# A two-layer diffusion backbone on Trainium2: smaller overflow blocks in the expert stage, two sweeps for the down product, and weights loaded in wide rows

## What was changed

Overflow blocks hold 64 slots (EXTRA) instead of 128, at most 14 of them instead of 10. Their gate, up and down products use the form that the experts' 64 slots already have, with two column groups (the new functions wide and down), so that they fill half the columns of a bank. In layer 0 the down product first runs all its matmuls with 64 slots and then all those with 32, where before it changed between the two at each of the four steps of the contraction. TensorE turns the hidden rows between the two halves of the next expert's gathered rows, and ScalarE copies the hidden rows out first. The gate and up weights are laid out with rows 8p to 8p+7 of the matrix on partition p, so a partition receives one run of 16 KB and not eight of 2 KB; to match, the gathered rows are turned with columns taken at a stride of 8. The down weights keep their layout. The routing code gets the block and slot numbers with other integer steps.

```diff
...
     (1, "m0", 1): 3, (1, "m1", 1): 1, (1, "m2", 1): 0, (1, "o", 0): 2, (1, "o", 1): 3,
 }
 CAP = (96, 64)
-MORE = 10
+MORE = 14
+EXTRA = 64
 NBLK = NE + MORE
 EXPERT_SLOTS = ((3, 4, 5), (0, 1, 2))
 SCALE = DH ** -0.5
...
                         name = ("eg_mm", "eu_mm", "ed_mm")[j]
                         sp.wait_ge(s[name], e - 1)
                     dst = RING[:, EXPERT_SLOTS[u][j], :].rearrange("p (k n) -> p k n", n=n)
-                    sp.dma_start(dst, w[l, e, :, :].rearrange("(k p) n -> p k n", p=P)).then_inc(s[f"wl{3 * u + j}"], 16)
+                    form = "(p k) n -> p k n" if j < 2 else "(k p) n -> p k n"
+                    sp.dma_start(dst, w[l, e, :, :].rearrange(form, p=P)).then_inc(s[f"wl{3 * u + j}"], 16)
 
                 sp.wait_ge(s["y_mm"], c0["y_mm"] + 2 * len(active(l)))
                 expert_part(0, 0)
...
                         with sp.If(b < nblk):
                             e = sp.value_load(meta[0:1, bass.ds(b, 1)], min_val=0, max_val=NE - 1)
                             for j, w in enumerate(("w_gate", "w_up", "w_down")):
-                                src = a[w][l, bass.ds(e, 1), :, :].rearrange("o (k p) n -> p (o k) n", p=P)
+                                form = "o (p k) n -> p (o k) n" if j < 2 else "o (k p) n -> p (o k) n"
+                                src = a[w][l, bass.ds(e, 1), :, :].rearrange(form, p=P)
                                 dst = RING[:, EXPERT_SLOTS[u][j], :].rearrange("p (k n) -> p k n", n=FE if j < 2 else D)
                                 sp.wait_ge(s[("eg_mm", "eu_mm", "ed_mm")[j]], b + NE - 1)
                                 sp.dma_start(dst, src).then_inc(s[f"wl{3 * u + j}"], 16)
...
                         pe.wait_ge(s[f"xg_ev{half}"], e)
                     for k in range(4):
                         c = 4 * half + k
-                        mm = pe.transpose(bank[half][:, k * C:(k + 1) * C], xg[0:C, u, c * P:(c + 1) * P], ident[0:C, 0:C])
+                        x = xg[0:C, u, :].rearrange("p (i k) -> p k i", k=KD)[:, c, :]
+                        mm = pe.transpose(bank[half][:, k * C:(k + 1) * C], x, ident[0:C, 0:C])
                     mm.then_inc(s[f"xg_mm{half}"], 1)
+
+                def wide(bk, u, w, c):
+
+                    for k in range(KD):
+                        for q in range(2):
+                            mm = pe.matmul(bk[64 * q:64 * q + 64, 0:256], xT[:, u, k * c:k * c + 64], w[:, k, 256 * q:256 * q + 256],
+                                           start=k == 0, stop=k == KD - 1)
+                    return mm
+
+                def down(u, w):
+
+                    for k in range(KF):
+                        x = heT[:, u, (k % 2) * P + 64 * (k // 2):(k % 2) * P + 64 * (k // 2) + 64]
+                        for q in range(2):
+                            mm = pe.matmul(bank[5][64 * q:64 * q + 64, :], x, w[:, k, 512 * q:512 * q + 512],
+                                           start=k == 0, stop=k == KF - 1)
+                    return mm
 
                 def first(e, j):
                     bk, u, (done, count) = bank[2 + j], e % 2, (("e_silu", e), ("e_he", e))[j]
                     if e:
                         pe.wait_ge(s[done], count)
                     w = weights(e, j)
-                    for k in range(KD):
-                        for q in range(2):
-                            mm = pe.matmul(bk[64 * q:64 * q + 64, 0:256], xT[:, u, k * C:k * C + 64], w[:, k, 256 * q:256 * q + 256],
-                                           start=k == 0, stop=k == KD - 1)
+                    mm = wide(bk, u, w, C)
                     for k in range(KD if C > 64 else 0):
                         for q in range(4):
                             mm = pe.matmul(bk[32 * q:32 * q + 32, 256:384], xT[:, u, k * C + 64:k * C + 96], w[:, k, 128 * q:128 * q + 128],
...
                         if C > 64:
                             pe.wait_ge(s["ed_ev1"], e)
                     w = weights(e, 2)
-                    for k in range(KF):
-                        x = heT[:, u, (k % 2) * P + 64 * (k // 2):(k % 2) * P + 64 * (k // 2) + 64]
-                        for q in range(2):
-                            mm = pe.matmul(bank[5][64 * q:64 * q + 64, :], x, w[:, k, 512 * q:512 * q + 512],
-                                           start=k == 0, stop=k == KF - 1)
-                        if C > 64:
+                    mm = down(u, w)
+                    if C > 64:
+                        for k in range(KF):
                             x = heT[:, u, 2 * P + 32 * k:2 * P + 32 * k + 32]
                             for q in range(4):
                                 mm = pe.matmul(bank[6][32 * q:32 * q + 32, 0:256], x, w[:, k, 256 * q:256 * q + 256],
...
                     first(e, 1)
                     if e < NE - 1:
                         gather_turn(e + 1, 0)
+                    turn_hidden(e)
+                    if e < NE - 1:
                         gather_turn(e + 1, 1)
-                    turn_hidden(e)
                     second(e)
 
                 nblk = pe.value_load(meta[0:1, MORE:MORE + 1], min_val=0, max_val=MORE)
                 def turn(half, u):
 
                     for k in range(4 * half, 4 * half + 4):
-                        mm = pe.transpose(bank[half][:, (k % 4) * P:(k % 4 + 1) * P], xg[:, u, k * P:(k + 1) * P], ident)
+                        x = xg[0:EXTRA, u, :].rearrange("p (i k) -> p k i", k=KD)[:, k, :]
+                        mm = pe.transpose(bank[half][:, (k % 4) * EXTRA:(k % 4 + 1) * EXTRA], x, ident[0:EXTRA, 0:EXTRA])
                     mm.then_inc(s[f"xg_mm{half}"], 1)
 
                 pe.wait_ge(s["xgl0"], 16 * (NE // 2 + 1))
...
                             pe.wait_ge(s["xg_ev1"], b + NE + 1)
                             pe.wait_ge(s["e_he"], b + NE)
                             pe.wait_ge(s[f"wl{3 * u}"], (i + 1) * 16 + 8 * NE)
-                            for k in range(KD):
-                                mm = pe.matmul(bank[2][:, :], xT[:, u, k * P:(k + 1) * P], wg[:, k, :], start=k == 0, stop=k == KD - 1)
-                            mm.then_inc(s["eg_mm"], 1)
+                            wide(bank[2], u, wg, EXTRA).then_inc(s["eg_mm"], 1)
+                            pe.wait_ge(s[f"xgl{1 - u}"], (i + 1 + u) * 16 + 8 * NE)
                             pe.wait_ge(s[f"wl{3 * u + 1}"], (i + 1) * 16 + 8 * NE)
-                            for k in range(KD):
-                                mm = pe.matmul(bank[3][:, :], xT[:, u, k * P:(k + 1) * P], wu[:, k, :], start=k == 0, stop=k == KD - 1)
-                            mm.then_inc(s["eu_mm"], 1)
-
-
-                            pe.wait_ge(s[f"xgl{1 - u}"], (i + 1 + u) * 16 + 8 * NE)
+                            wide(bank[3], u, wu, EXTRA).then_inc(s["eu_mm"], 1)
+
+
                             turn(0, 1 - u)
 
                             pe.wait_ge(s["e_he"], b + NE + 1)
                             pe.wait_ge(s["ht_ev"], b + NE)
-                            for k in range(KF):
+                            for k in range(2):
                                 mm = pe.transpose(bank[4][:, k * P:(k + 1) * P], he[:, u, k * P:(k + 1) * P], ident)
                             mm.then_inc(s["ht_mm"], 1)
                             turn(1, 1 - u)
 
                             pe.wait_ge(s["ht_ev"], b + NE + 1)
                             pe.wait_ge(s["ed_ev0"], b + NE)
-                            pe.wait_ge(s["ed_ev1"], b + NE)
                             pe.wait_ge(s[f"wl{3 * u + 2}"], (i + 1) * 16 + 8 * NE)
-                            for n in range(2):
-                                for k in range(KF):
-                                    mm = pe.matmul(bank[5 + n][:, :], heT[:, u, k * P:(k + 1) * P], wd[:, k, n * 512:(n + 1) * 512],
-                                                   start=k == 0, stop=k == KF - 1)
-                            mm.then_inc(s["ed_mm"], 1)
+                            down(u, wd).then_inc(s["ed_mm"], 1)
 
             for l in range(DEPTH):
                 layer(l)
...
                     if e >= 2:
                         act.wait_ge(s["e_he"], e - 1)
                     act.activation(eg_s[:, u, 0:4 * C], bank[2][:, 0:4 * C], ACT.Silu).then_inc(s["e_silu"], 1)
+                    hidden(l, e)
                     if e < NE - 1:
                         gathered(e + 1)
-                    hidden(l, e)
                     store(e)
-                if C == 64:
-                    act.sem_inc(s["ed_ev1"], NE)
 
                 nblk = act.value_load(meta[0:1, MORE:MORE + 1], min_val=0, max_val=MORE)
                 act.wait_ge(s["xg_mm1"], NE + 1)
                 act.wait_ge(s["eu_mm"], NE - 1)
-                act.copy(xT[:, 0, 512:1024], bank[1][:, :]).then_inc(s["xg_ev1"], 1)
+                act.copy(xT[:, 0, 4 * EXTRA:8 * EXTRA], bank[1][:, 0:4 * EXTRA]).then_inc(s["xg_ev1"], 1)
                 with act.Fori(0, MORE // 2) as i:
```

(79 more changed lines are left out.)

## The program it belongs to

```python
def moe(h, w_router, router_bias, w_gate, w_up, w_down):
    """Grouped routing: sigmoid scores, group score = sum of top-2 biased scores in group,
    top-1 group, top-2 experts inside it, weights = normalised unbiased scores. SwiGLU experts."""
    B_, L, D = h.shape
    t = h.reshape(B_ * L, D)
    scores = jax.nn.sigmoid((t @ w_router).astype(f32))
    sel = scores + router_bias.astype(f32)
    group_score = lax.top_k(sel.reshape(-1, N_GROUPS, EXP_PER_GROUP), GROUP_SCORE_TOPK)[0].sum(-1)
    g_idx = jnp.argmax(group_score, axis=-1)
    in_group = (jnp.arange(N_EXPERTS) // EXP_PER_GROUP)[None, :] == g_idx[:, None]
    _, e_idx = lax.top_k(jnp.where(in_group, sel, -jnp.inf), TOP_K)
    wts = jnp.take_along_axis(scores, e_idx, axis=-1)
    wts = wts / jnp.sum(wts, axis=-1, keepdims=True)
    combine = jnp.sum(jax.nn.one_hot(e_idx, N_EXPERTS, dtype=f32) * wts[..., None], axis=1).astype(h.dtype)
    out = jnp.zeros_like(t)
    for e in range(N_EXPERTS):
        he = jax.nn.silu(t @ w_gate[e]) * (t @ w_up[e])
        out = out + combine[:, e:e + 1] * (he @ w_down[e])
    return out.reshape(B_, L, D)

def reference(...):
    for l in range(DEPTH):
        need_ctx = l < DEPTH - 1
        ...
        y, yc = mix_tokens(h, hc, rows, cols, w_in[l], conv_w[l], ...)
        x = x + g1 * y
        h = modulate(rmsnorm(x, norm2_g[l]), sh2, sc2)
        x = x + g2 * moe(h, w_router, router_bias, w_gate[l], w_up[l], w_down[l])
        if need_ctx:
            xc = xc + cg1 * yc
            hc = modulate(rmsnorm(xc, norm2_g[l]), csh2, csc2)
            xc = xc + cg2 * moe(hc, w_router, router_bias, w_gate[l], w_up[l], w_down[l])
    return rmsnorm(x, final_g)
```

## Where the time went without the edit

| what | before |
|---|---|
| median of three runs | 1953.54 us |
| the profiled execution's own time, and its span | 1955.52 us, 1953.7 us |
| TensorE busy | 1576.5 us (81%) |
| layer 0, 16 experts, first down product at 854.64 us, next one at 873.79 us | 19.15 us from expert to expert |
| layer 0, 800 to 1000 us: TensorE busy, clock granted, DMA | 97%, 1.00, 370 GB/s |
| layer 0, overflow blocks run | 2 |
| layer 0, last expert's down product ends; last block's down product ends | 1071.7 us; 1126.5 us |
| layer 1, 1800 to 1900 us: TensorE busy, clock granted, DMA | 73%, 0.95, 386 GB/s |
| layer 1, gate loads issued at 1738.42 and, six experts later, at 1844.85 us | 17.74 us from expert to expert |
| layer 1, overflow blocks run | 0 |

### One profiled run, no edit

The page is one execution under the profiler, slowest core; times in us unless marked ns, Lnnn a source line. Parts: engine busy times, 40 slices in busy tenths (PEclk is TensorE's granted clock), DMA queues, the critical chain, the costliest instruction groups (busy, mean ns, idle before and its releaser), DMA issues.

```text
span 1953.7 us, 23702 instructions
## 1 busy us (share of the span) xinstructions
PE 1576.5 (81%) x9797; PEld 894.9 (46%) x9797; DVE 725.5 (37%) x1366; ACT 334.6 (17%) x676; POOL 177.0 (9%) x170
## 2 busy tenths in 40 slices
PE   3998888769999985999999819896877984877762
PEld 1335458534444353555554405553854433444441
DVE  1334666854453152000101045378584434100002
ACT  2254110340000010000000013630032000000001
POOL 1003201230000000000000010130021000000000
PEclk9999999779999976999999958998989995998896
DMA  9641234201223867999999151131321417999994
GB/s 337 260 162 40 81 115 123 87 1 65 72 79 132 310 223 285 365 373 371 370 375 367 66 207 44 66 97 33 98 87 42 152 55 293 368 386 383 381 390 156
DMA packets 179200, 385.52 MB, mean 197 GB/s; under 512 B 37806, under 2 KB 42054, under 8 KB 172950
## 3 DMA queue, kind: packets, MB, share of 16 engines
q1 hardware_dynamic: 162246, 343.92, 49.1%
q0 software_dynamic: 8080, 27.50, 4.4%
q10 hardware_dynamic: 8768, 12.59, 1.7%
HBM read 356.64 MB, written 27.33 MB: 197 GB/s over the span
## 4 chain that ended last, share of the span: by engine, by line
PE 59%; SPq 14%; DVE 13%; DMA 6%; ACT 4%; issue 3%; POOL 0%; ACTq 0%; DVEq 0%; POOLq 0%
PE bank L1147 13%; SPq L581 11%; PE bank L1248 7%; PE bank L873 5%; PE bank L960 5%; PE bank L1170 4%; PE bank L1276 4%; PE bank L1252 3%; PE bank L812 2%; SPq L521 2%; PE bank L1281 2%; PE bank L897 2%; DMA RING<-in_w_up 1%; PE bank L1078 1%; DVE RING L1895 1%
## 5 line engine op out<-in xcount | busy, mean ns | idle before, releaser
L1248 PE MATMUL bank<-RING,WORK 128*64 128x256 f32 x2048 | 252.1, 403 | 51.0 <-DMA RING<-in_w_gate 34.4
L1248 PEld LDWEIGHTS bank<-RING,WORK 128*64 128x64 f32 x2048 | 162.0, 145 | 141.8 <-issue 85.4
L1147 PE MATMUL bank<-RING,HT 128*128 128x512 f32 x384 | 165.7, 593 | 1.7 <-DVE WORK L2102 1.7
L873 PE MATMUL bank<-HT,RING 128*128 128x512 f32 (+1 forms) x384 | 161.3, 575 | 4.9 <-DVE HT L1731 3.3
L1276 PE MATMUL bank<-RING,WORK 128*64 128x512 f32 x512 | 127.5, 608 | 18.2 <-ACT WORK L1591 15.6
L2286 DVE TENSOR_TENSOR WORK<-bank,WORK 128x384 f32<-128x384 f32 (+1 forms) x32 | 15.7, 491 | 339.9 <-PE bank L1248 170.9
L812 PE MATMUL bank<-RING,HT 128*128 128x496 f32 (+3 forms) x320 | 114.2, 514 | 2.9 <-DMA RING<-in_w_in 2.9
L1147 PEld LDWEIGHTS bank<-RING,HT 128*128 128x128 f32 x384 | 72.8, 190 | 93.1 <-issue 90.9
L873 PEld LDWEIGHTS bank<-HT,RING 128*128 128x128 f32 x384 | 74.0, 197 | 86.5 <-issue 81.0
L2277 DVE COPY WORK<-bank 128x512 f32<-128x512 f32 x32 | 22.1, 692 | 186.1 <-PE bank L1281 115.0
L812 PEld LDWEIGHTS bank<-RING,HT 128*128 128x128 f32 x320 | 61.7, 194 | 52.9 <-issue 44.8
(11 more groups left out here) (337 smaller groups left out, 1895.1 us busy)
## 6 DMA issues: line engine op xcount, KB each, us to landing
RING<-in_w_gate SPq DMA_DIRECT2D x34, 2048.0 KB, 10.7
RING<-in_w_up SPq DMA_DIRECT2D x34, 2048.0 KB, 13.6
RING<-in_w_down SPq DMA_DIRECT2D x34, 2048.0 KB, 16.5
RING<-in_w_mod SPq DMA_DIRECT2D x24, 2048.0 KB, 9.0
RING<-in_w_in SPq DMA_DIRECT2D x18, 2048.0 KB, 8.5
RING<-in_w_o SPq DMA_DIRECT2D x4, 2048.0 KB, 7.7
expert_rows<-WORK ACTq DMA_DIRECT2D x64, 128.0 KB, 6.3
expert_rows<-RING POOLq DMA_DIRECT2D x1, 5120.0 KB, 19.3
```

Source lines behind the costliest of these rows:

```text
L873: mm = pe.matmul(bank[i % 2][:, n], w[:, k, (c % 4) * P:(c % 4 + 1) * P], HT[:, k, n], start=k == 0, stop=k == KD - 1)
L1147: mm = pe.matmul(bank[n % 8][:, :], lhs[:, k, t * P:(t + 1) * P], w[:, k0 + k, :], start=k == 0, stop=k == nk - 1)
L1248: mm = pe.matmul(bk[64 * q:64 * q + 64, 0:256], xT[:, u, k * C:k * C + 64], w[:, k, 256 * q:256 * q + 256], start=k == 0, stop=k == KD - 1)
```

## A guess before measuring

TensorE was taken to bound layer 0 and the weight loads layer 1; 13 us (down product), 19 (overflow), 7 (loads) and 2 (routing) sum to 41 us saved, so 1912 us, range 1893 to 1933 us.

## Timing with the edit

The edit saved 2.4% of the run time.

The kernel after takes 1905.93 us (median of four runs, 1898.73 to 1910.75), against 1951.57 us for the kernel before in the same comparison. The ratio is 0.9757, with a 95% interval of 0.9727 to 0.9787, so 2.4% or about 46 us came off; 1912 us was forecast, with a range of 1893 to 1933 us. The profiled execution of the kernel after took 1910.75 us, with a span of 1908.8 us and a mean clock of 0.904 (before: 1955.52 us, 1953.7 us, 0.909).

A forecast was written before the change was run, and what follows sets the result against it.

The forecast's parts named there:

- Overflow, forecast 19 us: Layer 0's overflow: two blocks of 64 slots at 12.7 us instead of 25.2 us, less waits for gathers, save 19 us.
- the wait for the gather: Layer 0's overflow: TensorE now waits some 3 us in each block for the next block's gather, which longer products hid before.
- Down product, forecast 13 us: Layer 0's experts: unbroken sweeps take 5.5 us instead of 6.31 us, saving 0.8 us for each of 16 experts, 13 us.
- Order of turns: Layer 0's experts: almost no gain, as the chain from up to down product stays as long; slower strided turns hide in gaps.
- Loads, forecast 7 us: Layer 1's weight loads: 16 KB runs for two of three matrices give 0 to 5% of 17.7 us, say 7 us in all.
- layer 0's loads would just keep up: Layer 0's weight loads: at 18.3 us an expert they need about 387 GB/s, which layer 1 reaches (386).
- Routing, forecast 2 us: Routing on VectorE: fewer linked steps give 2 us.
- The low end: The range's fast end, 1893 us: the loads gain 7%.

## Afterwards

### Why the prediction was right

**The main cause.** The kernel is 46 us faster because two stretches of layer 0, in which TensorE sets the pace, became shorter, and one of layer 1, in which the weight loads do, did too. By the timelines of the two kernels the overflow blocks (for the tokens beyond an expert's slots) gave 22.6 us, the 16 experts of layer 0 gave 14.7 us and layer 1's expert stage 6.2 us. The stretch ahead of layer 0's experts is 3.0 us shorter, but 1.8 us of that, a shorter wait for the sorting, is all that can be given to the change: kernels with the same code up to there scatter by 6 us in it. Undone one by one, the parts came back: with blocks of 128 slots and the old routing the kernel was 27 us slower than the kernel after, with a down product that changes between 64 and 32 slots at each step 15 us, and with weight rows of 2 KB 10 us. These add up to 52 us, more than 46 us; the ratio of each has an interval of 4 to 6 us to either side, and their stretches in the timelines, with the waits for the sorting, add up to 45.5 us.

**Overflow, forecast 19 us, measured 22.6 us.** The prediction took a block of 64 slots at 12.7 us (its terms, three products of 3.7 us and 1.7 us, make 12.8 us) instead of 25.2 us, twice, less 3 us in each for a wait for the next block's token rows. Two blocks ran, as before. The step that failed is the wait for the gather: there was none. It assumed that the rows of a block are fetched only while the block ahead of it runs. In truth GpSimd is a block further ahead. The gather of the second block's rows was issued at 1031.2 us and the one behind it at 1056.2 us, both before the first block's gate product at 1059.8 us, and they landed within 7.8 to 9.4 us. TensorE first asks for them ahead of the up products of the two blocks, at about 1065 and 1077.5 us. The buffer that such a gather needs is free as soon as the block two places ahead has been turned, and that is what the semaphore count in the code says. The trace of the kernel before showed it too: the gather of its second block's rows was issued at 1046.4 us, 32 us before the gate product of its first block.

That the forecast was off by 3.6 us only, and not by the 6 us of that wait, is luck: another error went the other way. The prediction took 25.2 us, the time of the first block before, for both. That block begins after 5.4 us of idleness at the lower of TensorE's two clock levels (1.2 GHz; granted clock 0.50 from 1078 to 1082 us), so its gate product took 9.14 us against 7.03 us in the second block, and the whole second block 23.2 us. In the kernel after it is the same: the first block starts after 4.8 us of idleness, with a granted clock of 0.50 from 1059.8 to 1062 us and 1.00 from 1064 us, so its gate and up products take 9.07 us and those of the second block 7.08 us. The blocks came out at 14.1 us and 12.3 us. So the two blocks gave 22.0 us where 25 us stood in the sum ahead of the waits, and the way into them 0.6 us.

**Down product, forecast 13 us, measured 14.7 us.** The prediction compared the alternating down product, 6.31 us, with the gate product's unbroken sweeps of as many columns, 5.5 us. It came out at 5.45 us, so 0.86 us for each expert, 13.8 us for 16; the rest is the first gate product, in which the granted clock left 0.50 sooner (5.71 us against 6.55 us for its first row of 32). The saving is a fixed cost of each change between matmuls 64 and 32 columns wide, 0.14 us: with 2, 4 and 8 changes for each expert the down product took 5.45, 5.73 and 6.32 us. Alternating between two banks at the same width cost nothing. The number of streamed columns changes with the width; where it changed alone, between two overflow products, all but about 0.05 us of the cost was gone. The Trainium skill, TensorEngine Tiling (Array Packing), section Key Properties, says that changing the tiling mode, and not just the tile, drains the engine; the runs agree that such a change has a cost and put 0.14 us on it, while the draining itself is in no row.

**Order of turns, forecast at almost nothing.** Against the kernel before this is what happened: from the up to the down product both kernels need 1.87 us. But the reason that the strided turns (TensorE's transposes of the gathered rows, now with columns taken at a stride of 8) cost nothing is the order. With the strided turns and the old order the gap was 2.08 us, and the 16 experts took 3.1 us more. The weight load of one turn took 0.140 us with packed and 0.202 us with strided columns (medians over 256), and eight strided turns in a row 0.97 us. Four of them still fit into the 0.75 us that VectorE needs for the product of gate and up, and eight don't. The Trainium skill, SBUF — State Buffer, section Door 1: The DMA port swizzle, has a note that accesses which leave a 16-byte line each time pay a penalty; at a stride of 32 bytes the turns here do, and they were slower.

**Loads, forecast 7 us, measured 6.2 us between the two kernels and 7.0 us with the rows and the columns of the turns alone undone.** The size was a choice within 0 to 5%, which no row of the kernel before could decide; that it fits is in part luck. The forecast that layer 0's loads would just keep up at 18.3 us for an expert came true: with rows of 2 KB and the short down product an expert took 18.29 us with no wait for weights, so the wide rows give nothing in layer 0. In layer 1 the expert stage takes 258.3 us and not 265.3 us, 2.7% less, and the rate over the same stretch is 391 GB/s instead of 381, 2.6% more. All six profiled kernels with wide rows have 256.2 to 259.3 us for layer 1's experts; the two with narrow rows have 264.5 and 265.3 us. The pace of the last nine experts scatters more, from 17.40 to 17.71 us with wide rows against 18.00 and 18.07 us with narrow ones; the 17.74 us that the prediction started from are an average over only six experts of the kernel before, where nine give 18.07 us. The Trainium skill, DMA: Bandwidth & Descriptors, section Why small descriptors are slow (HBM only), states about 3 cycles of overhead for each packet, with beats of 32 bytes. As an estimate by that page, two matrices in packets of 512 + 3 cycles instead of eight times 64 + 3, and the down weights unchanged, save 2.6% of the time. The 2.7% measured agree.

**Routing, forecast 2 us, measured about 3 us.** TensorE waited 10.8 and 8.9 us for the sorting in the two layers, where it had waited 12.6 and 9.9 us. With it the gains make 22.6 + 14.7 + 6.2 + 2.8 = 46.3 us, and the two spans differ by 44.9 us; the 1.4 us between them were lost in stretches that the change doesn't touch, and no cause was shown for them.

**The range.** The low end, 1893 us, doesn't follow from its reason: a gain of 7% in the loads is 7% of 16 times 17.74 us, 19.9 us in place of 7 us, and gives 1899 us. The result lies 7 us above that, so nothing hangs on it.

### What to carry to other kernels

Count how often a stream of matmuls changes its column-group width (how many columns of the array one matmul takes up), and let all of one width run before the next. A tail that nothing else overlaps is worth its full length, so size its blocks to the work that is likely there; here two blocks in 64 slots took 32.3 us and in 128 slots 54.9 us. Before adding a wait for a prefetch to a sum (here 6 us that never came), read from the semaphore count how many blocks ahead it is issued. A layout that helps the loads can slow the turns that read it; look for a gap in the chain where the slower turns fit, and measure both changes together.

### What the runs showed of the hardware that was not expected

- A change between 64 and 32 columns of the array, here always with a change of the number of streamed columns, costs about 0.14 us (0.15 us one way, 0.13 us back). A change of the streamed columns from 512 to 256 at one width costs about 0.05 us, and a change of bank at one width nothing (0.43 us for each pair of matmuls with it and without).
- A weight load of TensorE from float32 columns at a stride of 32 bytes takes 0.202 us, and from packed columns 0.140 us.
- With two of the three weight matrices in rows of 16 KB and not 2 KB, reads and writes together ran at 391 GB/s and not 381 GB/s.
- The entry into the overflow part, in which TensorE waits for ScalarE's first copy, took 4.5 to 6.4 us in kernels whose code there is the same: 4.8 us in the kernel after, 6.2 us with the down product in pairs. That is more than some of the parts compared here and would be mistaken for an effect if only totals were read. Its cause stays open.
